# Another table of leads for the list scheduler of an eight-layer kernel

**Profile.** The page is one execution under the profiler, slowest core; times in us unless marked ns, Lnnn a source line. Parts: engine busy times, 40 slices in busy tenths (PEclk is TensorE's granted clock), DMA queues, the critical chain, the costliest instruction groups (busy, mean ns, idle before and its releaser), DMA issues.

```text
span 1903.3 us, 25047 instructions
## 1 busy us (share of the span) xinstructions
PE 1863.6 (98%) x9884; PEld 1578.5 (83%) x9884; DVE 1223.1 (64%) x1796; ACT 1054.5 (55%) x1568; POOL 114.6 (6%) x91
## 2 busy tenths in 40 slices
PE   8999999999999999999999999999999999999999
PEld 7888998788888888899778888888788788877877
DVE  5654697865555555577876555696666569765754
ACT  5444577565444444576755444475665455666642
POOL 0000111000000000010200000020100000210000
PEclk9999999999999999999999999999999999999999
DMA  7555543245555556553325546553355545434553
GB/s 273 187 183 182 167 159 119 81 136 183 177 193 184 187 171 200 182 167 119 124 79 172 184 153 217 170 183 119 100 176 189 177 157 187 145 111 142 183 184 111
DMA packets 88742, 309.86 MB, mean 163 GB/s; under 512 B 9888, under 2 KB 10528, under 8 KB 88624
## 3 DMA queue, kind: packets, MB, share of 16 engines
q1 hardware_dynamic: 87840, 306.35, 48.6%
q0 software_dynamic: 496, 1.65, 0.2%
q10 hardware_dynamic: 288, 0.25, 0.0%
HBM read 307.16 MB, written 1.05 MB: 162 GB/s over the span
## 4 chain that ended last, share of the span: by engine, by line
PE 92%; DVE 4%; ACT 2%; issue 2%; DMA 1%; SPq 0%; POOL 0%; ACTq 0%; DVEq 0%
PE bank L1054 88%; PE bank L1051 4%; DVE WL L1875 1%; DVE XC L2023 1%; ACT WH L1444 1%; DMA RAW<-in_WALL_dram 1%; DVE CW L2033 0%; ACT PA L1444 0%; ACT L1444 0%; DVE STATS L2472 0%; DVE FR L1888 0%; ACT FR L1444 0%; DVE MO L2209 0%; DVE STATS L2201 0%; DVE XDD L2230 0%
## 5 line engine op out<-in xcount | busy, mean ns | idle before, releaser
L1875 DVE TENSOR_TENSOR WL<-RAW,WH 128x1024 fp32r<-128x1024 f32 (+2 forms) x602 | 708.4, 1185 | 517.2 <-ACT WH L1444 516.6
L1444 ACT ACTIVATE WH<-RAW 128x1024 fp32r<-128x1024 f32 (+2 forms) x602 | 616.5, 1030 | 619.0 <-PE bank L1054 609.6
L1054 PE MATMUL bank<-WH,XTH 128*128 128x512 f32 (+2 forms) x1440 | 553.8, 385 | 2.0 <-DVE WL L1875 1.8
L1054 PE MATMUL bank<-WL,XTH 128*128 128x512 f32 (+2 forms) x1440 | 548.3, 381 | 0.0
L1054 PE MATMUL bank<-WH,XTL 128*128 128x512 f32 (+2 forms) x1440 | 548.2, 381 | 0.0
L1054 PE MATMUL bank<-WH,FR 128*128 128x512 f32 x1136 | 352.1, 391 | 0.0
L1054 PEld LDWEIGHTS bank<-WH,XTH 128*128 128x128 f32 x1440 | 272.6, 189 | 52.8 <-DVE WL L1875 2.6
L1054 PEld LDWEIGHTS bank<-WL,XTH 128*128 128x128 f32 x1440 | 272.0, 189 | 51.6
L1054 PEld LDWEIGHTS bank<-WH,XTL 128*128 128x128 f32 x1440 | 272.6, 189 | 49.0
L1054 PEld LDWEIGHTS bank<-WH,FR 128*128 128x128 f32 x1136 | 209.6, 188 | 44.3 <-issue 1.0
L1054 PE MATMUL bank<-WL,FR 128*128 128x512 f32 x568 | 222.2, 391 | 0.0
(11 more groups left out here) (311 smaller groups left out, 1670.2 us busy)
## 6 DMA issues: line engine op xcount, KB each, us to landing
RAW<-in_WALL_dram SPq DMA_DIRECT2D x554, 512.0 KB, 3.3
RAW<-in_WALL_dram SPq DMA_DIRECT2D x38, 256.0 KB, 2.6
RAW<-in_WALL_dram SPq DMA_DIRECT2D x8, 448.0 KB, 3.3
X<-in_x_dram SPq DMA_DIRECT2D x4, 256.0 KB, 4.2
out_dram<-X SPq DMA_DIRECT2D x4, 256.0 KB, 2.0
ROWP<-in_ROWP_dram POOLq DMA_DIRECT2D x1, 672.0 KB, 10.3
CONSTS<-in_CST_dram POOLq DMA_DIRECT2D x1, 664.0 KB, 7.9
ROUNDED<-in_CSTR_dram POOLq DMA_DIRECT2D x1, 208.0 KB, 11.7
```

Source lines behind the costliest of these rows:

```text
L1054: return self.e.matmul(out, lhs, rhs, start=start, stop=stop, skip_group_check=True)
L1444: return self.e.activation(out, in_, func, **k)
L1875: self.e.tensor_tensor(lo, raw, hi.bitcast(F32), ALU.subtract).then_inc(*self.up("lo", j))
```

**Timings so far.**

| | us |
|---|---|
| median of 3 runs | 1905.71 (1902.99 to 1907.67) |
| the profiled execution | 1905.11 |
| its span | 1903.3 |
| ScalarE busy | 1054.5 |
| VectorE busy | 1223.1 |
| chain that ended last: TensorE's share | 92% |

**Task.**

```python
def swiglu(x, w_gate, w_up, w_down):                 # feed-forward, D_FF = 2816
    return (jax.nn.silu(x @ w_gate) * (x @ w_up)) @ w_down

# mixer layer: one projection w_in, split for three mixers, joined by w_out
#   ssd_mixer : depthwise conv over xbc, silu, a chunked state space scan forwards and
#               backwards, times silu(z), group norm
#   mla_mixer : q_lat, kv_lat -> norms -> w_uq, w_ukv -> head norms, rope,
#               softmax attention with 8 heads, norm
#   conv_mixer: b_gate * depthwise_conv(c_gate * h_in), group norm

# hybrid layer
    h = rmsnorm(x, norm_g)
    proj = h @ w_in
    aq, ak, av, az, bqk, bv, bi, bf, bo, bz, ga, gb = jnp.split(proj, idx, axis=-1)
    ...
    oa = diff_attention(q, k, v, lam)                # 8 heads, two softmax maps each
    oa = rmsnorm(oa, attn_norm_g) * (1.0 - lam_init)
    ya = (oa * jax.nn.silu(az)) @ w_out_a
    ...
    hb = mlstm_chunkwise(mq, mk, mv, i_pre, f_pre)
    yb = (jax.nn.sigmoid(bo) * rmsnorm(hb, mlstm_norm_g) * jax.nn.silu(bz)) @ w_out_b
    return x + (jax.nn.sigmoid(ga) * ya + jax.nn.sigmoid(gb) * yb) @ w_o
```

**Change tried.** One lead of 100 (for `lat`, `qk`, `heads` and the attention heads of the mixer layer, zero for the rest) becomes a table by kind of layer and by the generator's name. The three numbers 400, 30 and 60 (how far ahead a split is due; how much later an earlier product of a list may start and still be taken; how much later than the next block a TensorE group may start) become a rule by kind of layer. The feed-forward rule has the old numbers and no leads. The two generators named `head` get names of their own, and ScalarE's part of `cum` waits for its own `lat_y` writes as well.

```diff
-LEAD = 100
+LEAD = {
+    "ffn": {},
+    "mix": {"lat": 60, "qk": 500, "heads": 150, "mla_head": -50, "rows": 500, "rope1": 30, "kpe": 60, "states": -50, "skip": -200, "finish": 100, "flips": 30, "conv2": -50, "cn": -50},
+    "hyb": {"rows": 150, "chain": 60, "hconv": 300, "pair": 500, "hb": 100, "hb_t": 150, "bz": -200, "diff_head": 500, "oan": 500, "evicted": 300, "sums": -200},
+}
+RULE = {"ffn": (400, 30, 60), "mix": (510, 0, 60), "hyb": (740, 150, 0)}
...
         for i, st in enumerate(stages):
+            self.rule(st[0])
...
-    def go(self, gen, lead=0):
-
-        self.chains.append(Chain(gen, lead))
+    def rule(self, kind):
+        self.kind = kind
+        self.due, self.give, self.late = RULE[kind]
+
+    def go(self, gen):
+
+        self.chains.append(Chain(gen, LEAD[self.kind].get(gen.__name__, 0)))
         self.pull(self.chains[-1])
...
-            near = v + 120 + 400 >= self.at["P"] + 265 * (j - len(self.blocks))
+            near = v + 120 + self.due >= self.at["P"] + 265 * (j - len(self.blocks))
...
-        if best is None or when > limit + 60 * (self.engine(best) == "P"):
+        if best is None or when > limit + self.late * (self.engine(best) == "P"):
...
-            at = next(n for n, w in enumerate(whens) if w <= early + 30)
+            at = next(n for n, w in enumerate(whens) if w <= early + self.give)
...
-                self.go(head(h + 2), LEAD)
+                self.go(mla_head(h + 2))
...
-                self.go(head(h + 2))
+                self.go(diff_head(h + 2))
...
         w.wait_ge(*self.at("kpe_pool", (i, 1)))
+        for t in range(2):
+            w.wait_ge(*self.at("lat_act", (i, t, "y")))
         self.act(k.LBH[:, :], ps[:, :], ACT.Copy).then_inc(*self.up("cum_act", i))
```

More of the change, by code:

```diff
@@ L231, in __init__ @@
         self.ends, self.split_ends, self.owed, self.table = {}, {j: 0 for j in range(NSPLIT)}, [], None
+        self.rule("ffn")
         self.add("setup")
@@ L513, in qk, with mla_head @@
                 yield [(name, i, t)]
-        def head(h):
+        def mla_head(h):
             if h == 4:
@@ L538, in heads @@
             for h in range(2):
-                self.go(head(h), LEAD)
+                self.go(mla_head(h))
             yield "pv", i, 7
@@ L613, in mix @@
         for gen in (lat(), qk(0), qk(1), heads()):
-            self.go(gen, LEAD)
+            self.go(gen)
         for gen in (rows(), rope1(), kpe(), decay(), states(), conv(0), conv(1), conv(2), conv2(), cn()):
@@ L708, in hq, with diff_head @@
             yield [("qkf", i, j, 4 * n + c) for c in (0, 2)]
-        def head(h):
+        def diff_head(h):
             for j in range(2):
@@ L742, in hyb @@
         for gen in (rows(), chain(), self.steps([[("lam", i, 0)], [("lam", i, 1)]]), hconv(0), hconv(1), pair(0), hq(0, 0), hq(1, 0),
-                    hq(0, 1), hq(1, 1), hb(), head(0), head(1), bz(0), bz(1), oan(0), oan(1), u(0), u(1)):
+                    hq(0, 1), hq(1, 1), hb(), diff_head(0), diff_head(1), bz(0), bz(1), oan(0), oan(1), u(0), u(1)):
             self.go(gen)
```

**Outcome.** About level: a run takes 0.39% less time than it did.

The kernel takes 1897.58 us after the change (median of 6 runs, 1896.42 to 1901.44) against 1905.45 us before (1902.99 to 1907.67): a ratio of 0.9961, 95% interval 0.9948 to 0.9973, 7.9 us less. The profiled execution after took 1901.44 us, the slowest of the six, with a span of 1899.6 us; so its stages add up to less of a gain than the median shows.

A forecast was written before the change was run, and what follows sets the result against it. TensorE was taken to bound the kernel, busy 1863.6 of 1903.3 us. Half of 18.7 us idle (9.3) and a quarter of 10.2 (2.6) go, about 4 us of new waits come: 8 us less, 1898 us, range 1886 to 1910.

The forecast's parts named there:

- The bound: Whole kernel: TensorE is busy 1863.6 of 1903.3 us and matmuls stay, so only 39.7 us idle and clock losses can move.
- the start and the end: First and last stretches of the kernel: 7.2 and 3.6 us of TensorE's idle time, counted as fixed.
- The added wait on ScalarE costs nothing: On ScalarE: the wait the change adds is for ScalarE's own earlier work, so 0 us.
- The hybrid layers: Thickest stretches, 4.7 and 5.8 us idle: leads of 500 for pair and diff_head start chains earlier; half goes.
- The mixer layers: Thickest stretches, 3.7 and 4.5 us idle: longer leads for qk and heads move VectorE's work earlier; half goes.
- The rule: Splits due 7.4 us ahead keep blocks supplied; no lateness on TensorE removes planned waits; no size of its own.
- The new waits: Places where the new order errs as the old one did: about 4 us added.
- The strongest way to the other side: Four thickest stretches: blocked long-lead branches hold back others, earlier splits delay evictions; idle grows by half, 1915 us; slower 0.18.

**Why the time came out as forecast, and why two of its steps did not.**

The main cause: the hybrid layers' new order brings 17.2 us and the mixer layers' new order takes 10 to 12 us of it back. With the hybrid part alone the kernel took 1887.4 us against 1904.6 us before; with the mixer part alone it took 1916.7 us; with both 1897.6 us. The prediction of 1898 us met the sum by luck: it gave the hybrid layers too small a gain and the mixer layers a gain instead of a loss, and the two errors cancelled.

**The bound.** The prediction said that TensorE bounds the kernel, that no matmul changes, and that only its idle time and the clock can move. That held: 9884 matmuls and 1863.6 us busy before, 9884 and 1863.8 us after. It counted the start and the end as fixed, and they nearly are: 7.2 and 3.6 us idle before, 6.9 and 3.2 us after.

**The added wait on ScalarE costs nothing.** Not tested by itself. It is also in the kernel with the hybrid part alone, and the mixer layers of that kernel last 223.7 and 223.6 us against 224.2 and 223.7 us before, so it costs nothing that shows.

**The hybrid layers.** It said that leads of 500 for the pair and head chains start them earlier and take TensorE's waits for softmax away, and counted half of 10.5 us. The mechanism is right: the wait for PA fell from 4.5 to 0.8 us, those for the other branch tiles E and PT from 3.1 and 2.7 us to nothing, and the idle time in the two hybrid layers from 8.2 and 11.3 us to 2.1 and 5.3 us. With the leads and not the rule in the hybrid layers alone the kernel took 1894.9 us, 9.8 us less than before. The term was mis-sized: it was 5.3 us, and these layers gave 17 to 19 us. By the two profiles they are 18.2 us shorter, 12.0 us of it idle time and 6.2 us busy time for the same matmuls, at a granted clock of 0.99 and 1.00 before and 1.00 in both after. The forecast left that second part to the range.

**The mixer layers.** It said that longer leads move VectorE's work out of the stretch where VectorE is busy 45.5 of 50 us, and counted half of 8.2 us as gain. This is the step that failed. VectorE's load there did fall (to 32.9 us), but TensorE's idle time in a mixer layer rose from 6.1 and 6.9 us to 11.3 and 9.8 us, the busy time for the same matmuls rose by 1.3 and 4.7 us (granted clock 0.99 and 1.00 before, 0.99 and 0.98 after), and the layers became 6.5 and 7.6 us longer. The wait that grew most is for FR, the left operands that ScalarE and VectorE write for the products: 4.5 us in the first mixer layer, 1.1 us before. Most of the new idle time of that layer lies from 340 to 360 us (4.9 us instead of 0.9); 3.1 us of it end a chain through VectorE and GpSimd. The new leads without the new rule made the kernel 28.2 us slower than the old mixer part, the new rule without the leads about 22 us, both together 10.1 us.

**The rule.** It said that splits (VectorE's low parts of the weights) due further ahead keep the blocks supplied and that no lateness on TensorE removes planned waits. As a reason by itself this failed: the hybrid rule alone, without the leads, made the kernel 24 us slower (1928.3 us), with one wait of 5.7 us for a split. Only beside the leads does it help (1887.4 us against 1894.9 us with the leads alone). Leads and rule are one setting; their effects don't add.

**The new waits.** It allowed 4 us for places where the new order errs. The mixer layers alone lost 10 to 12 us on balance.

**The strongest way to the other side** was 1915 us, by grown idle time in the thick stretches. The kernel with the mixer part alone comes out there, at 1916.7 us, with grown idle time in the mixer layers. That its reason holds, that a branch with a long lead which can't start yet keeps others back, is not shown.

Why the mixer order looked good to the scheduler and is not: its own plan is a walk through the program with the table's estimates. The ends of TensorE's work in the plans beside the measured times:

| mixer layers | hybrid layers | plan, us | measured, us |
|---|---|---|---|
| old | old | 1866.2 | 1904.6 |
| old | leads alone | 1862.9 | 1894.9 |
| old | rule alone | 1878.0 | 1928.3 |
| old | new | 1857.7 | 1887.4 |
| new | new | 1844.2 | 1897.6 |
| heads' lead 100, else new | new | 1855.2 | 1899.5 |
| leads alone | new | 1858.7 | 1915.7 |
| rule alone | new | 1861.1 | 1909.3 |

(The kernel before took 1904.1 to 1904.6 us beside these runs, and 1903.2 us beside the last.)

In the hybrid layers the plan ranks the four settings as the chip does. In the mixer layers (the last five rows) it puts the old order third of five, and on the chip that is the best by 10 us: the plan promised 6.7 us less for each mixer layer and the chip took 6.5 and 7.6 us more.

What in the plan is wrong there stays open in the main. Three candidates were looked at. One is VectorE's stall of 4.06 us behind GpSimd's multiplication of 2.4 us, for which the table has no time. With the eviction that waits for it and the eviction's reader moved behind, the kernel took 1897.9 us, and with the eviction alone moved 1904.6 us; but there the multiplication took its time from VectorE at another place (2.88 us for an operation of 0.69), so these runs don't measure what it costs. Put into the table (worked out, not run: 2.4 us on GpSimd, and the eviction behind it), with the orders kept, it makes the plan's old mixer layer 0.7 us longer and the new one 4.0 us. That is about a quarter of the 13 to 14 us per layer by which plan and chip disagree, and doesn't turn the ranking. The second is the interleaving with 14 table loads of ScalarE instead of 9: with 8 loads the kernel took 1899.5 us. The third, the time between engines, was also only worked out: with 0.15 us added at every change of engine, the same class walking the two fixed orders gives about 227 us for the old mixer layer and 219 us for the new one, so an even charge doesn't turn the ranking. The shared sign in the traces of all the new mixer orders is TensorE waiting for FR, 4.5 to 8.3 us in the first mixer layer against 1.1 us in the old one.

**What to carry to other kernels.**

When a change touches several stages, cut the trace at each stage's own borders and run each stage's part alone: here half of the change was worth 17 us, the other half cost 10, and the total hid both. A list scheduler's plan is to be trusted only for the stage in which it ranks measured orders rightly, so run two or three settings for each kind of stage before searching a table of leads in it. Parameters such as leads and due dates are one setting: in the hybrid layers the pair brought 17 us, the leads alone 10, and the rule alone cost 24. A table of estimates needs the time of every engine that an order can put on a chain, also of one that is busy 6% of the span.

**What the runs showed of the hardware.**

VectorE and GpSimd do not overlap freely. In the kernel before, VectorE's operation on XDD, 1.23 us the second time, took 3.46 us beside GpSimd's multiplication of 2.41 us; VectorE's line and GpSimd's:

```profile
340.03 3.46 DVE L2230 TENSOR_TENSOR XDD<-XS,SPT 128x1024 f32<-128x1024 f32 x1
```

```profile
339.99 2.41 POOL L2590 TENSOR_TENSOR CW<-CW,RBC 128x1024 f32<-128x1024 f32 x1 [8.89 <-DVE CW L2033]
```

The excess, 2.23 us, is nearly GpSimd's whole operation, which began 0.04 us ahead; in the order with the eviction moved it was 2.18 us (2.87 less 0.69). The Trainium skill, page "SBUF — State Buffer", section "SBUF: two separate sides", says that the port pair which the two engines share is an exclusive lock: of a VectorE operation with two SBUF inputs and a GpSimd operation that reads SBUF, whichever starts first has it for its whole instruction, and the other fully blocks. The trace agrees: the excess is about the length of the operation that began first.

A change of table on ScalarE costs its load and no more at the places looked at. ScalarE's timeline in the kernel after:

```profile
316.82 0.20 ACT L1457 ACTIVATION_READ_ACCUMULATOR MP<-bank,STATS 128x1 f32 x1
317.04 1.28 ACT L1457 ACT_TABLE_LOAD   x1
318.33 1.06 ACT L1457 ACTIVATE XC<-XC 128x1024 f32<-128x1024 f32 x1
```

From the end of the operation ahead to the start of the next it is 1.31 us; at 348.04 us in the kernel before it is 1.30 us. The Trainium skill, page "ScalarE: Activation LUTs", section "What ACT_TABLE_LOAD costs", gives about 1283 ns for the load and about 1380 ns for a drain, 2.66 us in all. The trace agrees with the first number and shows no drain here; the measurement decides.

The clock is part of the price of idle time. In the first hybrid layer with the rule alone TensorE idled 15.5 us, and its granted clock was 0.98 on average over the layer; with leads and rule it idled 2.1 us at 1.00. The matmuls are the same, but the busy time was 341.5 us against 334.5 us. So 7.0 of the 20.4 us between these two layers are not idle time at all.
